# Homes for every tile of x, rotations in pieces, and fifteen weight slots multiplied without a split

## What was changed

x gets a buffer for each tile, in three regions, in six transfers that wait for nothing. GpSimd's sum of squares and copies go to VectorE (the own columns in four batches), and `x_own` comes by a transfer of its own. The angle tables and rotations are cut into pieces placed between splits. Slot 0 and the last two are loaded and split in parts. In attention the mask product shrinks to 66 columns, with the other keys masked by one more row of the rotary product (`q_one`, `kr_lo`), and r_k is spread by a transpose and not as two rounded halves. In the last stages ScalarE, not VectorE, rounds the activations. Fifteen slots are multiplied raw, as fp32, with unsplit activations. The diff, cut:

```diff
+DIRECT_UNITS = tuple([(("conv", c), 1) for c in range(KINDS * CHUNKS) if c % KINDS >= 2]
+                     + [(("bout", c), 1) for c in range(CHUNKS)] + [(("ple1", c), 1) for c in range(CHUNKS - 1)])
+QUARTERED = (SLOTS - 2, SLOTS - 1)
-X_CHUNKS = ((0, 1), (1, 4), (4, 8), (8, 12), (12, KT))
-X_RING = 8
-X_BEFORE_SLOT = {0: (0,), 1: (1,), 2: (2,), 4: (3,), 6: (4,)}
-WARM_PRODUCTS = 16
+X_CHUNKS = ((0, 1), (1, 2), (2, 4), (4, 8), (8, 12), (12, KT))
+X_HOME, X_PART = 8, 4
+X_BEFORE_SLOT = {0: (0,), 1: (1, 2), 2: (3,), 3: (4,), 4: (5,)}
+WARM_PRODUCTS = 24
+OWN_BATCH = 4
 # SyncE
-                    if b > X_RING:
-                        sp.wait_ge(x_split, b - X_RING)
-                        sp.wait_ge(x_squared, b - X_RING)
-                        sp.wait_ge(own_copied, b - X_RING)
+                if RAW_BEFORE[s] in DIRECT:
+                    sp.wait_ge(weights_used, RAW_BEFORE[s] + 1)
 # GpSimd
-            for k in range(KT):
-                pool.wait_ge(x_split, k + 1)
-                pool.tensor_copy(xo_hi[:, k, :], f32(x_hi[:, k, 0:TOK]))
-                pool.tensor_copy(xo_lo[:, k, :], f32(x_lo[:, k, 0:TOK]))
-                pool.tensor_copy(x_own[:, k, :], x_raw[:, k % X_RING, 0:TOK]).then_inc(own_copied, 1)
-                ...
-                    pool.tensor_tensor(total[:], total[:], squares[:, k % 2, :], ALU.add).then_inc(x_summed, 1)
 # TensorE
+            def direct_slot(stage, chunk, q, d, still):
+                s = slot_of(stage, chunk, q)
+                pe.wait_ge(raw_loaded[RAW_BUFFER[s]], 16 * RAW_LOADS[s])
+                for b in range(KPS):
+                    mm = pe.matmul(banks[0:OWN, dense_bank(d), :], still[:, q * KPS + b, :],
+                                   raw_slot(s)[:, b * CHUNK:(b + 1) * CHUNK], start=False, stop=False)
+                mm.then_inc(weights_used, 1)
-                    pe.matmul(dst, r_hi[:, i * TT + t, :], ident_r[:], start=True, stop=False)
-                    mm = pe.matmul(dst, r_lo[:, i * TT + t, :], ident_r[:], start=False, stop=True)
+                    mm = pe.transpose(dst, r_k[:, i * TT + t:i * TT + t + 1].to_broadcast([P, TOK]), ident[:])
-                            (q_both[:, h, :], kr_hi[:]), (q_both[:, h, :], kr_lo[:]), (ident_r[q, q], mask_r[q, :])]
+                            (q_both[:, h, :], kr_hi[:]), (ident_r[q, q], mask_r[q, 0:TOK]), (q_one[:, h, :], kr_lo[:])]
 # ScalarE and VectorE
+                    if s in DIRECT:
+                        continue
+            def round_operand(item):
+                ...
+                act.activation(dst, src, ACT.Copy).then_inc(operand_hi, 1)
+                if k:
+                    add_squares(k - 1)
+                if k % OWN_BATCH == OWN_BATCH - 1:
+                    ...
+                    dve.tensor_copy(xo_hi[:, tiles, :], f32(x_hi[:, tiles, 0:TOK]))
+                    dve.tensor_copy(xo_lo[:, tiles, :], f32(x_lo[:, tiles, 0:TOK])).then_inc(own_copied, 1)
-                if i == PAIRS // 2 + 1:
-                    rotate_queries(0)
+                if i == PAIRS // 2 - 1:
+                    rotate_queries(0, 0)
+                if i == PAIRS // 2:
+                    rotate_queries(0, 1)
+                if i == PAIRS - 1:
+                    rotate_queries(1, 0)
```

More of the change, by code:

```diff
@@ L181, with splits, prefetch_limit @@
 SUM_TILES, SUM_PARTITIONS, NORM = (UNIT[("conv", 0), 0] + n for n in (TAIL_LAG + 2, TAIL_LAG + 3, TAIL_LAG + 5))
+DIRECT = {SLOT_AT[u] for u in DIRECT_UNITS}
+QUARTERED = (SLOTS - 2, SLOTS - 1)
+SPLIT_SLOTS = [_s for _s in range(SLOTS) if _s not in DIRECT]
+SPLIT_NO = {_s: _n for _n, _s in enumerate(SPLIT_SLOTS)}
+RING_OF = {_s: _n % RING for _s, _n in SPLIT_NO.items()}
+def splits(s):
+    return sum(KPS if n in QUARTERED else 1 for n in SPLIT_SLOTS if n <= s)
+def prefetch_limit(s):
+    ahead = max(SPLIT_NO[n] for n in SPLIT_SLOTS if n <= s) + RING - 1
+    return SPLIT_SLOTS[min(ahead, len(SPLIT_SLOTS) - 1)]
 def both_halves(item):
@@ L205 @@
         TAIL_TURN[_item] = TURN["dense"] - 1 + len(TAIL_TURN)
+ROUNDED = [_i for _u in sorted(TURNS_AFTER) for _i in TURNS_AFTER[_u]
+           if _i[0] in ("aout", "ple0", "bout") or (_i[0] == "conv" and _i[1] % KINDS == 3)]
+ROUNDED_NO = {_i: _n for _n, _i in enumerate(ROUNDED)}
 K_ROOT = 4
@@ L251, in build @@
             "stage_region",
-            [("x_hi", [P, KT, T], F32R), ("x_lo", [P, KT, T], F32R), ("x_raw", [P, X_RING, T], F32),
+            [("x_hi", [P, KT, T], F32R), ("x_lo", [P, KT, T], F32R), ("x_raw", [P, X_HOME, T], F32),
              ("angle", [P, 4, TT * HALF], F32), ("total", [P, T], F32), ("p_raw", [P, 2, PLE_KT, TOK], F32),
-             ("mask", [P, T], F32)],
+             ("mask", [P, TOK], F32)],
             [("c_hi", [P, TT, LORA], F32R), ("c_lo", [P, TT, LORA], F32R), ("cT_hi", [P, LT, T], F32R),
@@ L334, in build @@
         raw_loaded = [sem(f"raw_loaded{i}") for i in range(HOMES)]
-        last_loaded = [sem(f"last_loaded{i}") for i in range(KPS)]
+        quarter_loaded = {s: [sem(f"quarter_loaded{s}_{i}") for i in range(KPS)] for s in QUARTERED}
         weights_hi, weights_split, weights_used = sems("weights_hi", "weights_split", "weights_used")
+        first_loaded, first_hi, first_split = sems("first_loaded", "first_hi", "first_split")
+        own_loaded = sem("own_loaded")
         cols_loaded, pos_loaded, mask_loaded, p_loaded = sems("cols_loaded", "pos_loaded", "mask_loaded", "p_loaded")
@@ L427, in own_tiles, with x_tiles, x_tile @@
             return slice(j * PER, (j + 1) * PER)
+        def x_tiles(a, b):
+            if a < X_HOME:
+                return B["x_raw"][:, a:b, :]
+            home, first = (G["x_next"], X_HOME) if a < X_HOME + X_PART else (N["x_end"], X_HOME + X_PART)
+            return home[:, a - first:b - first, :]
+        def x_tile(k):
+            return x_tiles(k, k + 1)[:, 0, :]
         block = ctx.enter_context(nc.Block())
@@ L501, in _, with copy_queries @@
+            def copy_queries(g):
+                heads = slice(g * GROUP, (g + 1) * GROUP)
+                pool.wait_ge(turn_hi, TURN_Q[g, 1] + 1)
+                wait_turn(pool, TURN_Q[g, 1])
+                pool.tensor_copy(q_one[0:ROPE, heads, :], f32(q_both[0:ROPE, heads, :])).then_inc(q_one_ready, 1)
+                pool.wait_ge(q_one_ready, 2 + g)
+            pool.wait_ge(kr_masked, 2)
+            copy_queries(0)
+            copy_queries(1)
             root(3, scale_q[0:TOK], var_q[0:TOK], TOK)
+            pool.wait_ge(root_ready, 4)
@@ L502, in _ @@
+            copy_queries(2)
+            copy_queries(3)
             for p in range(PAIRS):
@@ L553, in _ @@
                     mm.then_inc(weights_used, 1)
[L555 to L561, removed]
             def dense_slot(stage, chunk, q, d, still, rows):
                 s = slot_of(stage, chunk, q)
-                pe.wait_ge(weights_split, s + 1)
+                if s in QUARTERED:
+                    pe.wait_ge(weights_split, splits(s) - KPS + 1)
+                else:
+                    pe.wait_ge(weights_split, splits(s))
                 dst = banks[0:rows, dense_bank(d), :]
@@ L570, in dense_slot @@
                     w = slice(b * CHUNK, (b + 1) * CHUNK)
-                    if b and s == SLOTS - 1:
-                        pe.wait_ge(weights_split, s + b + 1)
-                    mh, ml = w_hi[:, s % RING, w], w_lo[:, s % RING, w]
+                    if b and s in QUARTERED:
+                        pe.wait_ge(weights_split, splits(s) - KPS + b + 1)
+                    mh, ml = w_hi[:, RING_OF[s], w], w_lo[:, RING_OF[s], w]
                     if len(still) == 2:
@@ L579, in dense_slot @@
                 mm.then_inc(weights_used, 1)
[L582 to L585, removed]
+            def direct_slot(stage, chunk, q, d, still):
[5 more added lines that the diff above has]
+                mm.then_inc(weights_used, 1)
+            pe.wait_ge(own_copied, KT // OWN_BATCH)
+            pe.wait_ge(c_taken_a, 1)
             for q in range(SPC):
                 dense_slot("cq", 0, q, DENSE["cq"], (xo_hi, xo_lo), TOK)
+                if q == 0:
+                    pe.wait_ge(x_summed, KT)
+                    for t in range(TT):
+                        mm = pe.matmul(banks[:, 1, STAT_COL + t:STAT_COL + t + 1], total[:, t * P:(t + 1) * P],
+                                       ones[:, 0:1], start=True, stop=True)
+                    mm.then_inc(stat_done, 1)
             def turn_latents(n):
@@ L606, in turn_latents @@
                 mm.then_inc(turned, 1)
+            pe.wait_ge(var_ready, 1)
             for j in range(CHUNKS):
@@ L879, in _ @@
                     wait_operand(stage, c, q)
-                dense_slot(stage, c, q, DENSE[stage] + c, still, 2 * OWN if both_halves(item) else TOK)
+                if slot_of(stage, c, q) in DIRECT:
+                    direct_slot(stage, c, q, DENSE[stage] + c, {"conv": u_all[:, :, HALO:], "bout": yc, "ple1": h3}[stage])
+                else:
```

(90 more changed lines are left out.)

213 lines of the change are left out of this document (129 added, 84 removed).

## What the kernel has to compute

```python
def mla_mixer(u, ...):                      # layer 0
    c_q, c_kv, k_rope, gate = split(u @ w_in)          # 512, 512, 64, 2048
    q  = (rmsnorm(c_q)  @ w_q_up)           # 16 heads of 128 + 64 rotary
    kv = (rmsnorm(c_kv) @ w_kv_up)          # keys 128, values 128 per head
    q, k = rope(rmsnorm(q)), rope(rmsnorm([k_nope, k_rope]))
    return (silu(gate) * softmax(q k^T * scale + causal) v) @ w_out
def shortconv_mixer(u, ...):                # layer 1
    b, c, hid, gate = split(u @ w_in)       # 4 x 2048
    return (silu(gate) * b * conv3(c * hid)) @ w_out
for i in range(2):
    u = rmsnorm(h, norm_g[i]); h = h + mixer_i(u)
    h = h + sigmoid(h @ ple_w_gate[i] + ple_b_gate[i]) * rmsnorm(p[i] @ ple_w_proj[i])
```

## Baseline

| | us |
|---|---|
| median of 3 runs | 687.05 (686.84 to 690.63) |
| the profiled execution's own time | 684.41 |
| its span, slowest core | 682.6 |
| PE / PEld / DVE / ACT / POOL busy | 621.6 / 458.9 / 526.9 / 473.9 / 85.9 |

### One profiled run, no edit

How to read it: one execution, slowest core, us unless ns; L and a number is a source line. 1 busy time by engine, 2 the same in 40 slices (tenths; PEclk the granted TensorE clock), 3 DMA queues, 4 the chain that set the end, 5 groups by cost and what they waited for, 6 DMA issues and landing times. The chain is left out here.

```text
span 682.6 us, 8612 instructions; the slowest of 8 cores (673.4 to 682.6 us)
## 1 busy us (share of the span) xinstructions
PE 621.6 (91%) x3364; PEld 458.9 (67%) x3364; DVE 526.9 (77%) x544; ACT 473.9 (69%) x523; POOL 85.9 (13%) x96
## 2 busy tenths in 40 slices
PE   7869999998999999999989997899898998889776
PEld 7869656666888888865546554666665666567555
DVE  2676889877455545687878998989889889799875
ACT  4546677795665655576787885777767776887684
POOL 2959110002110100000000631000000000000000
PEclk9979999997999999999989999899899998899998
DMA  8576689996111115599999999999999999999992
GB/s 253 163 228 233 219 284 325 338 322 220 62 63 62 62 63 185 172 327 340 348 344 338 327 343 348 344 346 336 326 350 339 347 337 328 349 340 342 341 332 84
DMA packets 29029, 184.50 MB, mean 270 GB/s; under 512 B 3195, under 2 KB 3963, under 8 KB 8637
## 3 DMA queue, kind: packets, MB, share of 16 engines
q1 hardware_dynamic: 28480, 183.51, 79.8%
q10 hardware_dynamic: 509, 0.43, 0.2%
HBM read 183.41 MB, written 0.52 MB: 269 GB/s over the span
## 5 line engine op out<-in xcount | busy, mean ns | idle before, releaser
L1198 DVE TENSOR_TENSOR w_lo<-w_raw,w_hi 128x2048 fp32r<-128x2048 f32 (+2 forms) x99 | 216.0, 2187 | 44.6 <-ACT w_hi L911 44.0
L911 ACT ACTIVATE w_hi<-w_raw 128x2048 fp32r<-128x2048 f32 (+2 forms) x99 | 179.8, 1818 | 51.3 <-PE banks L521 25.4
L577 PE MATMUL banks<-w_hi,u_both 128*128 128x512 f32 x192 | 83.0, 432 | 23.6 <-DVE w_lo L1198 22.9
L578 PE MATMUL banks<-w_lo,u_both 128*128 128x512 f32 x192 | 79.6, 415 | 0.0
L577 PEld LDWEIGHTS banks<-w_hi,u_both 128*128 128x128 f32 x192 | 38.0, 198 | 42.2 <-DVE w_lo L1198 21.0
L1198 DVE TENSOR_TENSOR w_lo<-raw_keys,w_hi 128x2048 fp32r<-128x2048 f32 x22 | 50.0, 2289 | 8.9 <-ACT w_hi L911 8.7
L1198 DVE TENSOR_TENSOR w_lo<-raw_ct,w_hi 128x2048 fp32r<-128x2048 f32 x22 | 50.0, 2285 | 8.5 <-ACT w_hi L911 8.5
L1198 DVE TENSOR_TENSOR w_lo<-raw_queries,w_hi 128x2048 fp32r<-128x2048 f32 x22 | 50.0, 2287 | 7.2 <-ACT w_hi L911 7.2
L519 PE MATMUL banks<-w_hi,u_hi 128*66 128x512 f32 x128 | 50.6, 395 | 1.6 <-DVE w_lo L1198 1.6
L911 ACT ACTIVATE w_hi<-raw_ct 128x2048 fp32r<-128x2048 f32 x22 | 42.0, 1914 | 13.6 <-PE banks L521 7.7
L911 ACT ACTIVATE w_hi<-raw_queries 128x2048 fp32r<-128x2048 f32 x22 | 41.8, 1911 | 12.3 <-PE banks L521 7.3
(11 more groups left out here) (271 smaller groups left out, 1479.9 us busy)
## 6 DMA issues: line engine op xcount, KB each, us to landing
w_raw<-in_w_conv SPq DMA_DIRECT2D x27, 1024.0 KB, 13.1
w_raw<-in_w_gate SPq DMA_DIRECT2D x16, 1024.0 KB, 7.3
raw_queries<-in_w_conv SPq DMA_DIRECT2D x11, 1024.0 KB, 13.2
w_raw<-in_w_ple SPq DMA_DIRECT2D x10, 1024.0 KB, 20.6
raw_ct<-in_w_conv SPq DMA_DIRECT2D x10, 1024.0 KB, 13.2
raw_keys<-in_w_conv SPq DMA_DIRECT2D x10, 1024.0 KB, 12.3
w_raw<-in_w_aout SPq DMA_DIRECT2D x9, 1024.0 KB, 6.4
w_raw<-in_w_kv SPq DMA_DIRECT2D x7, 1024.0 KB, 8.1
```

Source lines behind the costliest of these rows:

```text
L577: pe.matmul(dst, still[0][:, k, :], mh, start=k == 0, stop=False)
L578: mm = pe.matmul(dst, still[0][:, k, :], ml, start=False, stop=k == KT - 1)
L911: act.activation(w_hi[:, s % RING, 0:WIDTH[s]], raw_slot(s), ACT.Copy).then_inc(weights_hi, 1)
L1198: dve.tensor_tensor(w_lo[:, s % RING, 0:WIDTH[s]], raw_slot(s), f32(w_hi[:, s % RING, 0:WIDTH[s]]), ALU.subtract).then_inc(weights_split, 1)
```

## Forecast, written ahead of the run

The prediction took late feeding of TensorE to limit the first 80 us and transfers at 339 GB/s to bound about 290 to 665 us. Savings of 11 + 2 + 3 = 16 us gave 671 us, range 660 to 682.

## Timing with the edit

Faster: a run takes 1.3% less time than it did.

The changed kernel takes 679.11 us (median of 4 runs, 677.85 to 680.18) against 687.39 us before: ratio 0.9871, 95% interval 0.9827 to 0.9915. It is faster by 1.3%. The profiled execution took 680.18 us, its span on the slowest core, core 7, is 678.2 us. In some executions one die runs at a lower granted clock and the time is some per cent longer; ratios and intervals are of the fast executions, but on the third chip of the experiments nearly all, of the kernel before and of the changed ones, were of the slow kind.

A forecast was written before the change was run, and what follows sets the result against it.

The forecast's parts named there:

- forecast gain of 16 us: Whole kernel: 11 us at the front, 2 us from rotations and 3 us in attention, late stages counted as zero.
- The latent stage, 11 us: First 80 us: TensorE's late feeding and low clock removed, the stage then bound by its own products; 11 us off.
- TensorE's 7.8 us of waiting for `x_lo`: First 80 us: this wait, in step with ScalarE's 15.9 us wait for GpSimd's running sum, is removed.
- 2.6 us of low clock: At 44 to 60 us: granted clock of 0.84 costs about 2.6 us more, which the change removes.
- the added warm products: At the front: eight more warm products count against the gain, costing under 1 us.
- The wait for x's variance: At the front: this wait leaves the path as well; no separate size given.
- What came earlier is kept: Whole kernel: time saved in earlier stages stays saved to the end, 16 us in all.
- Rotations, 2 us: Before attention: rotations in quarters may recover some 2 us of the gaps.
- Attention, 3 us: Attention: mask product shrinks from 512 columns to 66 in sixteen heads, at 0.23 us for 512; 3 us saved.
- The late stages count as zero: About 290 to 665 us: transfers never idle at 339 GB/s, engine savings off the path, direct slots mostly absorbed; zero.
- The price of a direct slot: Late stages: 0.85 us for 512 columns, 3.4 us of TensorE per slot instead of 1.9; fifteen slots add 23 us.
- The rival, in which a slot takes 6.4 us: Late stages: raw products expose loads and passes, kernel ends near 700 us; slower by over 1% had chance 0.06.

The follow-up runs named there:

- second profile: The changed kernel run again without further change, as a control on a second chip beside the kernel before: 678.64 us, ratio 0.9779.
- first run: The profiled execution of the changed kernel on the first chip: 680.18 us; the median of 4 runs there is 679.11 us, ratio 0.9871.

## Review

### Why the prediction was right in direction and range, and partly for the wrong reasons

The prediction said 671 us, range 660 to 682, faster. Measured were 679.1 us (ratio 0.987); on another chip the same kernel took 678.6 us at a ratio of 0.978. The direction and the range held. The forecast gain of 16 us was twice the 8.3 us of the first chip and about the 15.9 us of the other.

**The main cause.** The kernel is faster because everything up to the end of attention ends 8 to 12 us earlier, so that the long transfer phase that begins there starts earlier too (12 us on core 3). This phase lasts 388 us before and 389 us after on the same core, at 339 and 338 GB/s in the mean, and sets the end. With the late transfers cut by half, and all products kept, the kernel took 660.7 us in place of 678. Ahead of that phase, the largest single part shown is a small one in the diff: the angle tables, worked out on VectorE in one piece of 7 us ahead of the ninth tile of x, were cut into five pieces. On core 3 of the kernel before, TensorE waits 5.7 us for that tile. The cut alone, put into the kernel before, made it 4.8 us faster (697.2 against 701.9 us on one chip), 3 us by the median core of each die. What the other edits of the front are worth is open. The changed kernel with the tables in one piece again, the limits on x's transfers back and the sum back on GpSimd still took 9.5 us less than the kernel before (692.4 against 701.9 us), and attention accounts for some 3 us of that. The Trainium skill, page "HBM Reference", section "Specifications (TRN2)", gives some 358 GB/s for each core when both of a pair stream. The trace agrees with a limit of this kind: core 3 had 339 GB/s over the 387 us from 281 to 668 us.

**The latent stage, 11 us.** The forecast took away TensorE's 7.8 us of waiting for `x_lo` and 2.6 us of low clock, less the added warm products. The size was right. From the first to the last start of its products the stage took 61.8 us on core 3 before and 51.6 us in a second profile of the changed kernel, on another chip, with no wait for `x_lo`. The 10.2 us are the 7.8 us of waits and about 2.4 us of low clock behind the longest of them: the products then started every 0.24 us and not every 0.13, 102 of them from 44 to 60 us where the changed kernel has 123. Core 3 in that stretch, before and in the second profile:

```profile
44.00:60.00 16.00, 15.93 (x102) 15.93 (x103) 8.83 (x10) 7.47 (x12) 15.92 (x24) 0.84 0.95 315
```

```profile
44.00:60.00 16.00, 16.00 (x123) 16.00 (x122) 14.65 (x45) 11.26 (x14) 0.00 (x0) 1.00 0.53 184
```

The stage ended 10.0 us earlier on core 3, 7.2 us by the median of the first run, 8.7 us in the second profile. The wait of 2 us for `w_lo` before the first product was not won: eight more warm products stand in its place, and the first product starts 0.5 us earlier (medians 10.25 and 9.7 us).

The cause was wrong. I read TensorE's wait together with ScalarE's 15.9 us for GpSimd's sum as one loop through the ring of x: GpSimd late with its sum, x's buffers free late, x late. With the ring's limits put back the kernel took 678.6 us, with the sum and two copies back on GpSimd 678.8 us, with both 680.1 us beside 678.6 us for the changed kernel on the same chip: 1.5 us together. With the limits back the transfers of 17 to 34 us were busy 0.55 on core 3 in place of 0.98, and the latent stage still ended at 61.8 us. In the kernel before, with only the angle tables cut and the loop whole, the wait for `x_lo` was 0.9 us. The failed step is the one that took ScalarE's longest wait for the wait that held TensorE. Of the 15.9 us, 8.6 are one wait, and in it GpSimd itself stood still for 6.6 us until VectorE had split the next tile: both engines waited for VectorE, which was at its angle tables. The waits view names VectorE for TensorE's wait, but not what VectorE was doing. That the 7.8 us went all the same is luck, since the sum had no term for the cut of the angle tables.

The wait for x's variance left the path as forecast: on core 3 the next products started 1.8 us behind the last latent product before, 0.4 us after.

**What came earlier is kept.** Partly wrong in the `cq` and gate stages. Between the end of the latents and `q`, the eight cores of the first run give back 2.8 us of their 7.2 (core 3: 10.0 us ahead, then 7.4); in the second profile they give back 0.4 us. The difference is the granted clock. Core 3 from 85 to 119 us, of the changed kernel in the first run and then in the second profile:

```profile
85.00:119.00 34.00, 34.00 (x154) 21.08 (x153) 30.32 (x27) 26.71 (x24) 0.80 (x2) 0.92 1.01 328
```

```profile
85.00:119.00 34.00, 34.00 (x162) 20.88 (x161) 31.45 (x25) 28.31 (x25) 2.74 (x2) 1.00 1.00 325
```

At either clock TensorE also waits 3.2 us for `w_lo` between 62 and 135 us on core 3, where it waited 1.5 us before, and this takes back what the variance had given.

**Rotations, 2 us.** Not seen: the stretch from `q` to keys took 22.0 us before and 21.5 us after by the medians. The gap ahead of the keys is gone, but the pieces of the rotation stand before VectorE's split of a slot of `q`, and TensorE waits there. Core 3, before and after:

```profile
155.37 0.77 PE L519 MATMUL banks<-cT_hi,w_hi 128*128 128x512 f32 x1 [1.56 <-DVE w_lo L1198]
```

```profile
145.07 0.36 PE L587 MATMUL banks<-w_hi,cqT_hi 128*66 128x384 f32 x1 [1.82 <-DVE w_lo L1312]
```

**Attention, 3 us.** Right in size: from keys to `aout` 124.5 us before, 120.6 us after in the first run, 121.6 us in the second profile. In that profile the product behind the narrow mask product starts 0.04 us after it on core 3, where one of 512 columns takes 0.23 us. No run puts the wide mask product back, so the term is read from the trace and not tested.

**The late stages count as zero.** Right, and for the reason given. With no direct slots at all the kernel took 678.2 us, on the chip where two kernels with them, and with the ring's limits or the sum put back, took 678.6 and 678.8 us. They do bring `bout` forward by 2.9 us: by the medians `conv` takes 190.2 us before, 190.0 us in the changed kernel without them and 187.5 us with them in the second profile, on another chip. `bout` and `ple1`, paced by transfers, take it back, and 0.3 us is left at the last product. `conv` itself is mostly bound by the engines, since half the transfers shorten it by 4.3 us only (183.2 us), and the two stages behind it by 11.5 us (96.0 to 84.5 us). The price of a direct slot was sized well. Records of its products in the second profile, two for each product, on core 3:

```profile
537.61 3.17 PE L652 MATMUL banks<-raw_keys,u 128*64 128x512 f32 x7
```

Seven records in 3.17 us, the last of them 0.59 us long: a spacing of 0.43 us, 0.86 us for a product, 3.4 us for a slot, as forecast. The rival, in which a slot takes 6.4 us, is refuted.

**What the sum left out.** It took back the low clock of the kernel before, and put no new one in its place. On the first chip cores 4 to 7 ran at 0.954 in the changed kernel where the kernel before had 0.973; they gained 2.6 us while the others gained 9.8 us, and the slowest core is the time. In the second profile both dies were at 0.985 and above. The stretch from 17 to 34 us of the changed kernel, core 7:

```profile
17.00:34.00 17.00, 17.00 (x116) 17.00 (x117) 13.47 (x25) 11.46 (x19) 0.00 (x0) 0.81 0.99 316
```

TensorE had no gap there, and yet 0.81 was granted. That is neither 2.4 GHz nor the level of 1.2 GHz, at which the products of the kernel before started every 0.24 us behind the wait of 5.7 us; it lies between the two. The Trainium skill, page "TensorE: Matmul & The Clock Gate", section "Seeing it yourself", tells of a peak-current limiter that takes a whole die to 13/16 of the clock, 0.8125, as long as the load lasts. The trace agrees in the level: 0.81 to 0.83 in this stretch on all eight cores of that run. It does not agree in the duration: core 3 was back at 1.00 from 40 to 60 us at the same products, and the second profile had 1.00 on all eight cores in the same stretch. Whether the changed kernel brings such a clock on more often than the kernel before is left open: the one pair of runs in which it did is the first.

### What to carry to other kernels

Where TensorE waits for an engine that is itself busy, read that engine's list in order of time just before the wait. A chain of small dependent steps put in one piece ahead of a tile can cost most of its length (5.7 of 7 us here), and in pieces between tiles it cost next to nothing (0.9 us). A long wait of a third engine in the same stretch can be a consequence of the same chain and not its cause. Find the phase that is bound by transfers and ask when it begins: here time saved ahead of it arrived at the end, and time saved on the engines inside it did not. To tell such a phase from one that is merely busy, shorten the transfers and keep the products.

### What the runs showed of the hardware

- One kernel on different chips: the kernel before took 687, 691, 695 and 702 us by its medians, the last with granted clocks of 0.88 to 0.95 on all cores. Differences of 1% can't be compared across chips.
- The same power operation on 128 x 4 elements on GpSimd takes either 1.02 or 3.00 us. In one execution of the kernel before with the angle tables in pieces it took 1.02 us on cores 0 to 3 and 3.00 us on cores 4 to 7. In the kernel before it took 1.02 us, in the changed kernel 3.00 us, both where GpSimd had had no work for 64 us and, with the sum back on GpSimd, where it had been idle for 5.5 us only. The cause was not found. Cores 0 and 4 of that one execution:

```profile
L496 POOL TENSOR_TENSOR r_x<-var_x,minus_half x1: 1023/1023/1023, 69.1 to 69.1; 128x4 f32<-128x4 f32 x1
```

```profile
L496 POOL TENSOR_TENSOR r_x<-var_x,minus_half x1: 3005/3005/3005, 68.1 to 68.1; 128x4 f32<-128x4 f32 x1
```

- An fp32 product of 512 columns takes 0.86 us at the upper clock level, two records of it, with 64 columns of weights; the pair of fp32r products it replaces starts every 0.47 us.
